# An encoder block on eight cores: two more weight slots, and row-norm statistics one tile ahead

### What does this kernel compute?

```python
h = rms_norm(x, attn_norm_w)                     # x: 2 x 4096 x 2048, f32
q, k, v, B, C, u = split(h @ w_in)               # 1024 256 256 1024 1024 1024
attn = banded_attention(q, k, v, sinks)          # |t - s| <= 128, 8 heads, 2 kv heads
conv = B * dwconv3(C * u)
mixed = concat(rms_norm(attn, wa), rms_norm(conv, wc))
x = x + mixed @ w_out
h = rms_norm(x, ffn_norm_w)
x = x + (silu(dwconv3(h @ w_gate)) * (h @ w_up)) @ w_down    # D_FF = 5632
y = rms_norm(x, final_norm_w)
```

### What was edited?

Six w_in slots instead of four. The loads of x are issued apart from the statistics; the first four w_in blocks wait for the x tile 2, two more for x tile 6. Slots 4 and 5 hold the first two q blocks and are used once; later blocks rotate through slots 0 to 3.

```diff
-W1BC = WOB0
+W1BC = WOB0 + 8192
-    wbuf = cv(WBUF, [4, 16, 128], BF16)
+    wbuf = cv(WBUF, [6, 16, 128], BF16)
+    def wslot(i):
+        return i if i < 6 else (i - 6) % 4
...
-    issue_w(4)
...
-    for t in range(3):
-        hrs[t] = a_s1(t)
+    for t in range(4):
+        a_dma(t)
+    issue_w(4, extra=[hxa[2]])
+    hrs[0] = a_s1(0)
     for t in range(11):
-        if t + 3 < 11:
-            hrs[t + 3] = a_s1(t + 3)
+        if t + 1 < 11:
+            hrs[t + 1] = a_s1(t + 1)
         a_s2(t, hrs[t])
+        if t + 4 < 11:
+            a_dma(t + 4)
+        if t == 2:
+            issue_w(6, extra=[hxa[6]])
...
-    issue_w(8)
+    issue_w(10)
```

```diff
-    stats_and_normalize(1)
...
+    for ti in range(4):
+        wo_mm(0, ti, list(range(8)), ti)
+    stats_and_normalize(1, 4)
+    for ti in range(4):
+        wo_mm(0, ti, list(range(8, 16)), ti)
+        wo_evac(0, ti, ti)
```

```diff
             if n == 3:
                 n2_stats(ti)
                 if ti >= 1:
-                    n2_transpose(ti - 1)
+                    n2_scale(ti - 1)
+                if ti >= 2:
+                    n2_transpose(ti - 2)
...
+    n2_scale(8)
+    n2_transpose(7)
     n2_transpose(8)
...
                 if gi == NGRP - 1 and n == 3:
-                    final_tile(ti)
+                    final_stats(ti)
+                    if ti >= 1:
+                        final_out(ti - 1)
+        if gi == NGRP - 1:
+            final_out(7)
```

More of the change, by code:

```diff
@@ L320, in emit @@
     b_vtok = Buf("vtok", VTOK, 5632)
-    b_wbuf = [Buf(f"wbuf{i}", WBUF + i * 4096, 4096) for i in range(4)]
+    b_wbuf = [Buf(f"wbuf{i}", WBUF + i * 4096, 4096) for i in range(6)]
     b_w1bc = Buf("w1bc", W1BC, 8192)
@@ L397, in emit, with issue_w @@
     nissued = [0]
-    def issue_w(upto):
+    def wslot(i):
+        return i if i < 6 else (i - 6) % 4
+    def issue_w(upto, extra=()):
         while nissued[0] < min(upto, len(blocks)):
             i = nissued[0]
-            s = i % 4
+            s = wslot(i)
             col = blocks[i][2]
-            hh = dma("pool", f"wb{s}", wbuf[:, s], w_in_v[:, :, col:col + 128], W([b_wbuf[s]]))
+            hh = dma("pool", f"wb{s}", wbuf[:, s], w_in_v[:, :, col:col + 128], W([b_wbuf[s]]) + list(extra))
             b_wbuf[s].wrote(hh)
@@ L407, in issue_w, with a_dma @@
             nissued[0] += 1
-    issue_w(4)
     tilesA = [(128 * i, 128) for i in range(10)] + [(1280, 2)]
-    def a_s1(t):
+    hxa = {}
+    def a_dma(t):
         r0, nr = tilesA[t]
@@ L417, in a_s1 @@
         b_xa[bi].wrote(hx)
+        hxa[t] = hx
+    def a_s1(t):
+        r0, nr = tilesA[t]
+        bi = t % 4
         h = op("act", lambda e: e.activation(
@@ L648, in emit, with stats_and_normalize @@
                 att_C(hq, u, pvb, dnb)
-    def stats_and_normalize(half):
+    def stats_and_normalize(half, b0=0):
         rg = _ranges(0, NQ)
-        bks = [bank[0], bank[1], bank[2]]
+        bks = [bank[b0], bank[b0 + 1], bank[b0 + 2]]
         deps = R([b_sq, b_small]) + W(bks)
@@ L657, in stats_and_normalize @@
                 h = op("pe", lambda e, c=c, cc=cc, m=m, off=off: e.matmul(
-                    ps[:, off:off + m], lhsT=ones, rhs=sq[:, c, cc:cc + m], start=(c == 0), stop=(c == 7)),
+                    ps[:, b0 * 512 + off:b0 * 512 + off + m], lhsT=ones, rhs=sq[:, c, cc:cc + m], start=(c == 0), stop=(c == 7)),
                     deps if first else ())
@@ L663, in stats_and_normalize @@
         b_sq.read(h)
-        h = op("act", lambda e: e.activation(out=rstdbc[:, half, :], in_=ps[:, 0:NQ], func=AF.Ln, scale=1.0 / 1024, bias=epsT),
+        h = op("act", lambda e: e.activation(out=rstdbc[:, half, :], in_=ps[:, b0 * 512:b0 * 512 + NQ], func=AF.Ln, scale=1.0 / 1024, bias=epsT),
                R(bks + [b_small]) + W([b_rbc]))
@@ L760, in tile_cols @@
         return slice(0, 1026, 1025), 2
+    n2_hr = {}
     def n2_stats(ti):
@@ L765, in n2_stats @@
         xfull = xres[:, ti, :] if ti < 8 else xhalo[0:2, :]
-        hbi = ti % 2
         hs = op("act", lambda e: e.activation(
@@ L773, in n2_stats, with n2_scale @@
             scale=1.0 / D, bias=epsT[0:m, :]), [hs])
-        hr = op("act", lambda e: e.activation(
+        n2_hr[ti] = op("act", lambda e: e.activation(
             out=st[0:m, ST_R2 + ti:ST_R2 + ti + 1], in_=st[0:m, ST_LN2 + ti:ST_LN2 + ti + 1], func=AF.Exp, scale=-0.5), [hl])
+    def n2_scale(ti):
+        cols, m = tile_cols(ti)
+        bx = b_xres[ti] if ti < 8 else b_xhalo
+        xfull = xres[:, ti, :] if ti < 8 else xhalo[0:2, :]
+        hbi = ti % 2
+        hr = n2_hr[ti]
         if ti == 8:
@@ L799, in n2_transpose, with wo_mm @@
         bank[tb[1]].read(h); b_h2T[ti].wrote(h, keep=True)
-    unit = 0
+    def wo_mm(n, ti, kcs, bk):
+        cols, m = tile_cols(ti)
+        deps = [wo_load[n]] + R([b_mix[c] for c in kcs]) + (W([bank[bk]]) if kcs[0] == 0 else [])
+        for kc in kcs:
+            h = op("pe", lambda e, kc=kc: e.matmul(
+                ps[0:m, bk * 512:(bk + 1) * 512], lhsT=mixT[:, kc, cols], rhs=wob[n % 2][:, kc, :],
+                start=(kc == 0), stop=(kc == 15)), deps if kc == kcs[0] else ())
+        bank[bk].wrote(h)
+        b_wob[n % 2].read(h)
+        for c in kcs:
+            b_mix[c].read(h)
@@ new lines, in wo_evac @@
+    def wo_evac(n, ti, bk):
+        cols, m = tile_cols(ti)
+        if ti < 8:
+            xr = xres[:, ti, n * 512:(n + 1) * 512]; bx = b_xres[ti]
+        else:
+            xr = xhalo[0:2, n * 512:(n + 1) * 512]; bx = b_xhalo
+        h = op("dve", lambda e: e.tensor_tensor(out=xr, in0=ps[0:m, bk * 512:(bk + 1) * 512], in1=xr, op=ALU.add),
+               R([bank[bk], bx]))
+        bank[bk].read(h); bx.wrote(h)
+    for ti in range(4):
+        wo_mm(0, ti, list(range(8)), ti)
+    stats_and_normalize(1, 4)
@@ L802, in emit @@
+    for ti in range(4):
+        wo_mm(0, ti, list(range(8, 16)), ti)
+        wo_evac(0, ti, ti)
+    unit = 4
     for n in range(4):
         for ti in range(9):
-            cols, m = tile_cols(ti)
+            if n == 0 and ti < 4:
+                continue
             bk = unit % 4
             unit += 1
[L807 to L822, removed]
+            wo_mm(n, ti, list(range(16)), bk)
@@ L823, in emit @@
+            wo_evac(n, ti, bk)
             if n == 3:
@@ L905, in emit, with final_stats @@
     out_h = []
-    def final_tile(ti):
+    fin_hr = {}
+    def final_stats(ti):
         if hwf[0] is None:
@@ L916, in final_tile, with final_out @@
                                               scale=1.0 / D, bias=epsT), [hs])
-        hr = op("act", lambda e: e.activation(out=st[:, ST_R3 + ti:ST_R3 + ti + 1], in_=st[:, ST_LN3 + ti:ST_LN3 + ti + 1], func=AF.Exp, scale=-0.5), [hl])
+        fin_hr[ti] = op("act", lambda e: e.activation(out=st[:, ST_R3 + ti:ST_R3 + ti + 1], in_=st[:, ST_LN3 + ti:ST_LN3 + ti + 1], func=AF.Exp, scale=-0.5), [hl])
+    def final_out(ti):
+        xfull = xres[:, ti, :]
         hh = op("dve", lambda e: e.scalar_tensor_tensor(out=xfull, in0=xfull, scalar=st[:, ST_R3 + ti:ST_R3 + ti + 1], in1=wfbc,
-                                                        op0=ALU.mult, op1=ALU.mult), [hr] + R([b_xres[ti], b_wfbc]))
+                                                        op0=ALU.mult, op1=ALU.mult), [fin_hr[ti]] + R([b_xres[ti], b_wfbc]))
         b_xres[ti].wrote(hh); b_wfbc.read(hh)
```

### What did one profiled run look like?

The page is one execution under the profiler, slowest core; times in us unless marked ns, Lnnn a source line. Parts: engine busy times, 40 slices in busy tenths (PEclk is TensorE's granted clock), DMA queues, the critical chain, the costliest instruction groups (busy, mean ns, idle before and its releaser), DMA issues.

```text
span 1601.7 us, 19680 instructions; the slowest of 8 cores (1587.3 to 1601.7 us)
## 1 busy us (share of the span) xinstructions
PE 1432.2 (89%) x8143; PEld 696.7 (43%) x8288; DVE 452.8 (28%) x480; ACT 297.5 (19%) x412; POOL 163.9 (10%) x148
## 2 busy tenths in 40 slices
PE   1486987999969986999999999999999999999982
PEld 1353464444424443444444444444444444444431
DVE  3230055222132144222222222222222222222334
ACT  5310294211210043111100111100111100111013
POOL 1010100111100101111100111100111100110000
PEclk9997999999989998999999999999999999999997
DMA  9509701777785705987764687863777943874324
GB/s 261 105 10 90 76 5 13 68 70 73 95 225 116 92 1 45 112 77 73 73 87 71 66 79 68 84 99 46 74 77 69 102 73 51 78 68 62 63 63 184
DMA packets 291972, 129.95 MB, mean 81 GB/s; under 512 B 256936, under 2 KB 287912, under 8 KB 288168
## 3 DMA queue, kind: packets, MB, share of 16 engines
q0 software_dynamic: 286976, 96.48, 55.7%
q1 hardware_dynamic: 4908, 32.21, 5.6%
HBM read 216.75 MB, written 8.39 MB: 141 GB/s over the span
## 4 chain that ended last, share of the span: by engine, by line
PE 86%; ACT 4%; issue 3%; DVE 3%; DMA 2%; another core or an unknown queue 1%; SPq 0%; ACTq 0%; DVEq 0%; POOLq 0%
PE ps L861 20%; PE ps L872 19%; PE ps L933 18%; PE ps L540 15%; PE ps L809 7%; PE ps L487 2%; PE ps L605 1%; DMA arena<-x_ext 1%; DMA arena<-w_in 1%; ACT arena L912 1%; PE ps L468 1%; PE ps L577 1%; PE ps L657 1%; ACT arena L767 1%
## 5 line engine op out<-in xcount | busy, mean ns | idle before, releaser
L861 PE MATMUL ps<-arena 128*128 128x512 bf16 (+1 forms) x2069 | 329.2, 307 | 4.1 <-DVE arena L797 0.9
L933 PE MATMUL ps<-arena 128*128 128x512 bf16 x1380 | 306.4, 381 | 17.5 <-DVE arena L941 14.6
L872 PE MATMUL ps<-arena 128*128 128x512 bf16 x1380 | 313.6, 380 | 1.6
L540 PE MATMUL ps<-arena 128*128 128x512 bf16 (+2 forms) x1505 | 236.4, 308 | 21.1 <-DMA arena<-w_in 17.5
L861 PEld LDWEIGHTS ps<-arena 128*128 128x128 bf16 x2112 | 159.6, 97 | 176.0 <-issue 3.9
L933 PEld LDWEIGHTS ps<-arena 128*128 128x128 bf16 x1408 | 137.9, 98 | 185.5 <-issue 22.1
L872 PEld LDWEIGHTS ps<-arena 128*128 128x128 bf16 x1408 | 135.0, 98 | 165.0
L540 PEld LDWEIGHTS ps<-arena 128*128 128x128 bf16 x1536 | 114.1, 97 | 143.4 <-issue 21.7
L883 ACT ACTIVATE arena<-ps,arena 128x1024 f32<-128x1024 f32 x44 | 53.0, 1204 | 631.0 <-PE ps L861 631.0
L889 DVE SCALAR_TENSOR_TENSOR arena<-ps,arena 128x1024 f32<-128x1024 f32 x44 | 56.5, 1284 | 338.2 <-ACT arena L883 338.2
L941 DVE TENSOR_TENSOR arena<-ps,arena 128x512 f32<-128x512 f32 x128 | 88.4, 691 | 203.4 <-PE ps L933 198.4
(11 more groups left out here) (71 smaller groups left out, 641.0 us busy)
## 6 DMA issues: line engine op xcount, KB each, us to landing
arena<-w_gate POOLq DMA_DIRECT2D x44, 512.0 KB, 6.7
arena<-w_up POOLq DMA_DIRECT2D x44, 512.0 KB, 6.7
arena<-w_down POOLq DMA_DIRECT2D x16, 1408.0 KB, 10.7
arena<-w_in POOLq DMA_DIRECT2D x36, 512.0 KB, 6.8
arena<-x_ext SPq DMA_DIRECT2D x18, 1024.0 KB, 16.2
arena<-w_out POOLq DMA_DIRECT2D x4, 2048.0 KB, 18.7
y<-arena SPq DMA_DIRECT2D x8, 1024.0 KB, 3.9
arena<-biast SPq DMA_DIRECT2D x2, 768.0 KB, 6.3
```

The costliest lines, as they stand in the source:

```text
L540: h = op("pe", lambda e, kc=kc, cc=cc, m=m, off=off: e.matmul(ps[:, set_ * 1536 + off: set_ * 1536 + off + m], lhsT=wbuf[:, s, kc, :], rhs ...
L861: h = op("pe", lambda e, kc=kc, cc=cc, m=m, off=off: e.matmul(ps[:, off:off + m], lhsT=gub[:, sg, kc, :], rhs=h2T[:, kc, cc:cc + m], start ...
L872: h = op("pe", lambda e, kc=kc, cc=cc, m=m, off=off: e.matmul(ps[:, 1536 + off:1536 + off + m], lhsT=gub[:, su, kc, :], rhs=h2T[:, kc, cc: ...
L933: h = op("pe", lambda e, kc=kc: e.matmul(ps[:, bk * 512:(bk + 1) * 512], lhsT=actb[ab][:, kc, ti * 128:(ti + 1) * 128], rhs=wdb[k % 2][:, ...
```

### How long did it take before?

| what | value |
|---|---|
| time, median of 3 | 1599.95 us (1597.68 to 1599.97) |
| profiled execution | 1602.75 us; span of the slowest core 1601.7 us |
| TensorE matmul busy | 1432.2 us, 89% of the span |
| VectorE, ScalarE busy | 452.8 us, 297.5 us |
| one w_in block of 50 matmuls (line 540) | 7.8 us |
| wait for the q blocks' w_in on the chain, from 115.29 us | 18.16 us |
| 16 projection matmuls (809), 16 transposes (790) on the chain | 3.42 to 3.56 us, 1.05 us |
| last norm: square on ScalarE (912), scaling on VectorE (918) | 2.01 us, 2.35 us |
| y store, issue to landing | 3.9 us per 1 MB |
| transfers' share of the 16 DMA engines, 0 to 40 us | 0.97 |

### Did it help?

New time over old: 0.9649, so faster.

The kernel takes 1542.9 us (median of 8, 1541.53 to 1544.95) against 1599.23 us before: 56.3 us less, ratio 0.9649, 95% interval 0.9638 to 0.9661. The profiled execution took 1543.31 us, with spans of 1536.8 to 1542.3 us on its cores; before they reached from 1587.3 to 1601.7 us.

What follows compares the result with a forecast made beforehand. The prediction took TensorE's queue to be stopped by chains on other engines or by transfers, every term a wait with no matmul made cheaper. The terms 15 - 2 + 4 + 15 + 17 = 49 us gave 1551 us, range 1537 to 1565.

Steps and rivals of the forecast that it cites:

- Last norm: Final norm after the FFN: pipelined, VectorE's 0.69 + 2.35 us set 3.1 per tile, not 5.9; 17 us gained.
- The 2 us kept back: End of the kernel: 8 MB of stores at 3.9 us each may bind, so 17 us taken instead of 19.
- Second norm: Norm before the FFN: TensorE's own 3.46 + 1.05 us sets the pace, near 4.6 per tile, not 6.45; 15 us gained.
- First stage: First projections: two q blocks loaded beforehand cover 2 x 7.8 us of later loads' 18.2 us; about 15 us gained, 2 charged.
- The charge of 2 us: Before the first v matmul: two more w_in blocks share the first 50 us, which transfers fill; 2 us lost.
- The way to a slower kernel that was feared: First k and v blocks, starved by w_in held behind the third x tile, start 55 us later: about 1606 us; slower 0.02.
- Statistics: Group-B statistics: 32 output-projection matmuls (7 us) moved ahead cover the 3.8 us wait, the 11.9 us remain; 4 us gained.

### Why was the prediction right, and what it had too small?

The forecast was 1551 us, 49 us faster; measured were 1542.9 us, 56.3 us faster, inside the range of 1537 to 1565 us. The main cause, shown by putting single parts back, is two norms whose scaling stood in front of the next eviction in VectorE's queue (5.9 us per tile in the last norm, now 3.2), and in the second norm also held up TensorE's transposes (6.45 us per tile, now 4.35). With the last norm alone put back the kernel took 1562.2 us (19.3 us more), with the second norm alone 1560.2 us (17.3 us more): 36.6 of the 56.3 us. The two extra weight slots bring about 10 us and the statistics 5 us. The sum came nearer than its terms did: the first stage was priced 3 us too high, the other three together 6 us too low, and 5 us of the whole appear in no single part. Every term was priced as a wait alone; the slow matmuls that came behind two of the waits were left out.

**Last norm, said to bring 17 us: brought 19.3.** With the scaling one tile late, VectorE's eviction and scaling were to set the pace, 3.1 us per tile. The mechanism was right. Before, each tile cost 5.9 us: eviction 0.69, square on ScalarE 2.01, two small activations, scaling 2.35, and only then the next eviction, which needed none of these but stood behind them. By the Trainium skill (Perfetto Trace Analysis, Tensor Engine Instruction), VectorE and ScalarE run their execution queues strictly first in, first out. The trace agrees: with the old order back, each next eviction began as the scaling ended, 5.91 us after the last. With the scaling one tile late the interval is 3.2 us, VectorE's own 0.69 + 2.35 and gaps. The 2 us kept back because 8 MB of stores might bind were not needed: the stores took 4.6 us each, 37 us in a row, but overlapped and fitted into the last 26 us.

**Second norm, said to bring 15 us: brought 17.3.** Before, eight intervals between evictions took 51.6 us, 6.45 each; TensorE's own projection and transposes were to set the pace instead, near 4.6 us. They do, and the term was mis-sized mostly by the transposes: 16 of them take 0.89 us when TensorE comes to them without a stop, not the 1.05 us that the rows of before show after one, so the tile takes 4.35 us. The forecast's 3.46 + 1.05 had also been rounded up by 0.09 us. The tail behind the last projection tile also became shorter, from 10.0 to 8.0 us, which the sum left out. How far the work is moved matters: with scaling and transposes both one tile late the kernel took 1575.7 us, 15.6 us slower than with the old norm whole, since TensorE then came to each tile's transposes before the scaling had begun.

**First stage, said to bring 15 us less 2: brought about 10.** Two q blocks loaded beforehand were to cover 15 us of the wait for the q blocks' weights, and their loads to cost 2 us at the start. The wait of 17.5 us before the first q block was read on the slowest core and went as forecast there (the q blocks start 16.2 us earlier). But it was 7.4 to 11.5 us on the seven other cores. With the first stage alone put back the wait was 7.5 to 11.9 us and the kernel took 1552.6 us, 9.7 us more. The charge of 2 us for the two additional early blocks did not come: the first v matmul moved from 57.45 to 58.27 us on the same core. Its wait grew from 15.3 to 23.9 us all the same, because TensorE came to it sooner; a longer wait with the same end costs nothing. The way to a slower kernel that was feared, first k and v blocks starved by the later w_in loads, did not come either. That x is loaded ahead of w_in brought nothing: with six slots and the old order the kernel took 1541.4 us. By the Trainium skill (DMA: Bandwidth & Descriptors, Queues, rings and completion order), each DMA engine goes round the queues that have work, a packet at a time. No run here shows these turns themselves; what the traces show is that the engines were as good as full (a transfer share of 0.98 or more in each ten us from 10 to 50 us), and that either order put the first v matmul of core 4 at 54 to 58 us.

The wait before the q blocks also cost clock. Busy time by stretch on core 4, before and then after (length; busy us of TensorE, its weight loads, VectorE, ScalarE and GpSimd; granted clock of TensorE, DMA share, GB/s):

```profile
116.00:134.00 18.00, 0.54 (x6) 0.37 (x6) 1.11 (x2) 0.39 (x1) 4.34 (x4) 0.64 1.07 119
134.00:160.00 26.00, 25.77 (x154) 12.09 (x157) 0.00 (x0) 3.08 (x3) 3.42 (x3) 0.92 0.72 70
```

```profile
116.00:134.00 18.00, 17.80 (x120) 9.30 (x122) 2.25 (x3) 2.44 (x3) 5.05 (x4) 1.00 1.07 122
134.00:160.00 26.00, 25.77 (x169) 12.46 (x171) 0.00 (x0) 3.08 (x3) 3.43 (x3) 1.00 0.92 80
```

After standing, TensorE was granted 0.92 over these 26 us and 0.79 in the first 9.7 of them, and its first 50 matmuls took 9.68 us instead of 7.75: 1.9 us that came back beside the wait.

**Statistics, said to bring 4 us: brought 5.0.** As forecast, the 32 projection matmuls moved ahead cover the 3.8 us before the statistics, and the wait for the eight multiplies stays (11.9 us before, 11.8 after), as the second halves wait for all of them at once. What the forecast left out is again the clock. The 24 matmuls of the statistics on core 4, before and then after (start, us, what):

```profile
448.79 5.37 PE ps L657 x24
```

```profile
434.29 2.28 PE ps L671 x15
...
436.64 1.32 PE ps L671 x8
```

After standing they took 5.37 us at a granted clock of 0.70; straight behind the moved matmuls they took 3.67 us (434.29 to 437.96) at 1.00. With the statistics alone put back they took 5.26 us again. The 1.7 us and the wait of 3.8 are nearly all of this core's 5.6 us.

**What stays open.** The four parts put back one by one give 19.3 + 17.3 + 9.7 + 5.0 = 51.3 us, 5 us less than the whole. Each difference is good to 2 or 3 us, and the first stage differs between executions of the same instructions (17.5 us on one core in one profile, 11.9 us at most in another). On the mean of the eight cores of the profiled executions, taken stage by stage, the parts give 9.4 us for the first stage, 18.6 for the second norm, 4.6 for the statistics and 20.0 for the last norm: 52.6 of 54.3 us. Of the 1.7 us left, 1.3 are the first stage, where core 4's late load before makes the difference. The rest of the 5 us may lie in how far the slowest core stands above the others and in the noise of the medians; that was not settled, nor why one core's load lagged.

### What carries over to other kernels?

When a short operation that frees a buffer stands in an engine's queue behind a long one that waits for a third engine, the chain of all three becomes the time per tile; emit the long one a tile later, and its consumer so late that the long one has ended when the consumer's engine arrives. One tile too few can be worse than none, so count the durations between the two. Price a stop of TensorE with the slower matmuls behind it: here 1.7 and 1.9 us came on top of waits of 3.8 and 17.5 us. Read a wait on all cores before pricing it: the slowest core's figure is what one execution gave, not what the wait is worth.

### What was not expected of the hardware?

Here short stops cost twice. With the second norm's transposes one tile late instead of two TensorE stood 3.3 us per tile, and the granted clock of that stretch (545 to 612 us) was 0.90; some of its projection tiles took about 5.06 us for 16 matmuls that take 3.47 at the full 2.4 GHz. In one such tile the granted clock was 0.50 from 568.4 to 571.2 us, the 1.2 GHz level, and the weight loads start 0.43 us apart there, near twice the 0.22 us of a matmul at full clock:

```profile
568.66 0.15 PEld L826 LDWEIGHTS ps<-arena 128*128 128x128 bf16 x1 [0.28 <-issue]
569.09 0.15 PEld L826 LDWEIGHTS ps<-arena 128*128 128x128 bf16 x1 [0.28 <-issue]
```

With the pipelined order TensorE was granted 1.00 in the same work, 550 to 576 us on core 4. Four of the seven intervals from 546.86 to 608.36 us were long ones, 4 x 1.6 = 6.4 us, more than what this kernel cost beyond what was expected of it (32.8 us against 28). The other three tiles ran at full clock after the same stop (1.00 from 576.8 to 581.3 us); what decides between the two is not shown.
